# Order of copies, place of a bias table and place of a norm's sums in a 2-layer hybrid encoder step

### Which function is being tuned?

```python
def swiglu(x, w_gate, w_up, w_down):
    return (jax.nn.silu(x @ w_gate) * (x @ w_up)) @ w_down
...
for layer in range(DEPTH):
    x = x + FFN_RES * swiglu(rms_norm(x, ffn_norm1), ffn1_w_gate, ffn1_w_up, ffn1_w_down)
    h = rms_norm(x, mix_norm)
    y = mla_mixer(h, ...) if layer < N_A_LAYERS else (sink attention over shared K/V, with bias) @ swa_w_o
    x = x + y
    x = x + FFN_RES * swiglu(rms_norm(x, ffn_norm2), ffn2_w_gate, ffn2_w_up, ffn2_w_down)
...
def sink_attention(q, k, v, bias, valid, sinks):
    s = jnp.einsum('bnqgrd,bnkgd->bngrqk', q, k) * (SWA_HEAD_DIM ** -0.5) + bias[None]
    m = jnp.maximum(jnp.max(s, axis=-1, keepdims=True), sink)
    p = jnp.exp(s - m)
    p = p / (jnp.sum(p, axis=-1, keepdims=True) + jnp.exp(sink - m))
    return jnp.einsum('bngrqk,bnkgd->bnqgrd', p, v)
```

### What was edited?

1. First units: on ScalarE the two conversions of unit 0's down weights and the third held copy go ahead of the four hides; on VectorE the block that reads this copy goes ahead of two weight sums and the four hides.
2. The bias table of the attention lies in the weight buffer (columns 4096 to 5631 of `raw`) instead of `work`. Its ten loads are issued before the parking of the residual and the later query weights; they wait for the end of the third FFN's down conversions. One weight piece of the last FFN, which lands in the table's place, waits until the table is read.
3. Last entry: the squares of the first half and their additions are spread over the slots; GpSimd's additions there leave the entry but for the last; TensorE sums them after the first step of the second half instead of the third; VectorE's order in the entry is new: first scaling and low parts, then additions.

```diff
--- before.py
+++ after.py
@@ -286,7 +286,7 @@
     w_pt = spare[:, 2048:3072].rearrange("p (e k n) -> p e k n", e=2, k=2)
     w_sbias = spare[:, 3072:3072 + KVH * SKEYS].rearrange("p (g k) -> p g k", g=KVH)
     w_stat = spare[:, 3648:3696].rearrange("p (s k) -> p s k", s=3)
-    w_bias = work[:, 1920:1920 + 8 * BAND].rearrange("p (t k) -> p t k", t=8)
+    w_bias = raw[:, 4096:4096 + 8 * BAND].rearrange("p (t k) -> p t k", t=8)
     w_p = [t.rearrange("p (r k) -> p r k", r=4) for t in (work[:, 3712:3712 + 4 * (BAND + 1)], wp1[:, 0:4 * (BAND + 1)])]
     w_kc = [t.rearrange("p (b g k) -> p b g k", b=2, g=2) for t in (work[:, 0:4 * SKEYS], work[:, 4 * SKEYS:8 * SKEYS], spare[:, 0:4 * SKEYS])]
     w_vc = [[work[:, 4484:4740], work[:, 4740:4996]], [work[:, 1600:1856], work[:, 3456:3712]],
@@ -568,6 +568,8 @@
             sp.wait_ge(d_lo, 2 * QUADS * i)
         for e in range(4):
             sp_piece(sp, i, 0, plain_raw(e))
+        if i == 3:
+            sp.wait_ge(b_s, NW)
         sp_piece(sp, i, 0, 4)
 
     def sp_second(sp, i):
@@ -870,15 +872,15 @@
         act_hold(act, i, 1, 0, 2)
         act_silu(act, i, 1, (0, 0))
         factor_hi(8)
+        act_down(act, i, 0, 0)
         act_combos(act, i, "t4")
+        act_hold(act, i, 1, 0, 4)
+        act_down(act, i, 0, 1)
         factor_hi(9)
         act.wait_ge(b_lo, 20 * (i + 1))
         for mh in PLAIN_AT:
             act_hide(act, i, 0, mh, None, PLAIN_AT)
-        act_down(act, i, 0, 0)
-        act_hold(act, i, 1, 0, 4)
         factor_hi(10)
-        act_down(act, i, 0, 1)
         act_silu(act, i, 1, (1, 0))
         act_silu(act, i, 1, (1, 1))
         factor_hi(11)
@@ -1166,10 +1168,10 @@
         dve_turned(dve, i, "t4")
         dve_sum(dve, i, 1, 1, ("s1", "s3"))
         dve_combos(dve, i, "t4")
+        dve_block(dve, i, 1, 0, (1, 1))
         dve_sum(dve, i, 1, 1, ("s2", "s4"))
         for mh in PLAIN_AT:
             dve_hide(dve, i, 0, mh, None, PLAIN_AT)
-        dve_block(dve, i, 1, 0, (1, 1))
         low(9)
         low(10)
         dve_block(dve, i, 1, 0, (0, 1))
@@ -1233,7 +1235,7 @@
 
     def pool_enter(pool, i):
 
-        for d in range(1, DT):
+        for d in range(1 if i == 1 else DT - 1, DT):
             norm_add(pool, N_FFN[i], d, 0)
             if i == 1 and d == 2:
                 pool_plain(pool, i, 0)
@@ -1826,8 +1828,6 @@
                 for d in (2 * k, 2 * k + 1):
                     norm_square(act, s, d, 1)
         elif i == 3:
-            for d, h in BY_HALF[0:DT]:
-                norm_square(act, s, d, h)
             act_std(act, s, 0)
             act_combos(act, i, "b11")
             for d in range(3):
@@ -1876,31 +1876,26 @@
         def out(d):
             dve_out(dve, base + DT + d + 1, psa[:, 2 + d % 2, :], d, 1, 1.0)
         dve.wait_ge(back_h[1], 16)
-        for d in range(3):
-            out(d)
+        out(0)
         dve_rstd(dve, s, 0)
-        dve.wait_ge(out_mm, base + DT + 2)
-        for d in range(2):
+        out(1)
+        for d in range(DT):
             dve_scaled(dve, 3, d, 0)
-        out(3)
-        for d in range(2, 6):
-            dve_scaled(dve, 3, d, 0)
-            dve_combo(dve, 3, "b11", d - 2, d - 1)
-            if d % 2:
-                out(4 + (d - 2) // 2)
-        norm_add(dve, s, 1, 1)
-        norm_add(dve, s, 2, 1)
-        for d in range(6, DT):
-            dve_scaled(dve, 3, d, 0)
-            dve_combo(dve, 3, "b21", d - 6, d - 5)
+            if d >= 2:
+                dve_combo(dve, 3, "b11" if d < 6 else "b21", (d - 2) % 4, (d - 2) % 4 + 1)
+            if d in (2, 4, 7):
+                out({2: 2, 4: 3, 7: 4}[d])
+        for k in (2, 3):
+            dve_combo(dve, 3, "b21", k, k + 1)
+        for p in range(1, 4):
+            norm_add(dve, s, p, 1)
+        out(5)
+        for p in range(4, 6):
+            norm_add(dve, s, p, 1)
         out(6)
-        for p in range(3, 5):
-            norm_add(dve, s, p, 1)
-        dve_combo(dve, 3, "b21", 2, 3)
-        dve_combo(dve, 3, "b21", 3, 4)
+        norm_add(dve, s, 6, 1)
         out(7)
-        for p in range(5, DT):
-            norm_add(dve, s, p, 1)
+        norm_add(dve, s, 7, 1)
         dve_rstd(dve, s, 1)
 
     def dve_enter0(dve):
@@ -2183,7 +2178,7 @@
         for i in range(DT, N_OUT):
             for k in range(DT):
                 pe_out_step(pe, i, k)
-            if i == DT + 2:
+            if i == DT:
                 pe_norm_sum(pe, N_FFN[3], 0)
 
     def pe_value_rows(pe):
@@ -2266,7 +2261,10 @@
             for j in groups_in(Q_STEPS, t):
                 if j >= DT - FIRST_QUERIES:
                     window_hi(act, "swao", j - (DT - FIRST_QUERIES))
+            for j in groups_in(O_STEPS, t - 1) if t else ():
+                norm_square(act, N_FFN[3], *BY_HALF[j])
         s_heads_hi(NSW - 1)
+        norm_square(act, N_FFN[3], *BY_HALF[DT - 1])
 
     def pair(out, s):
 
@@ -2320,6 +2318,8 @@
                 new_keys(1)
             if t >= NW and t % 2 == NW % 2 and t < NW + 4:
                 new_keys((t - NW) // 2 + 2)
+            for j in groups_in(O_STEPS, t - 1) if t else ():
+                norm_add(pool, N_FFN[3], j, 0)
 
     def dve_window(dve):
         dve_rstd(dve, N_SWA, 0)
@@ -2556,14 +2556,7 @@
         sp.wait_ge(stored, 32)
         sp.wait_ge(p_mm, 3 * PRODUCTS * SEVENS)
         sp.dma_start(kv, a["kv_out"]).then_inc(kv_back, 16)
-        for h in range(2):
-            sp.wait_ge(n_sq, sq_base(N_SWA) + DT * (h + 1))
-            sp.wait_ge(n_lo, 16 * PLAIN_OF[N_SWA] + DT * (h + 1))
-            sp.dma_start(park[:, h, :], xs[:, lot(h, DT * HT)]).then_inc(park_h[h], 16)
-        for j in range(4, DT):
-            window_load(sp, "swaq", j)
-
-        sp.wait_ge(n_std, 2 * (SUM_OF[N_SWA] + 1))
+        sp.wait_ge(d_lo, 2 * QUADS * 3)
         sp.wait_ge(bias_out, 16)
         rows = lambda t, n: t[:, CHUNK - 1:CHUNK - 1 + n * (RELS - 1)].rearrange("t (q w) -> q t w", w=RELS - 1)
         for b in range(2):
@@ -2574,6 +2567,13 @@
             for b2 in range(2):
                 first = b2 * HD + r * SQ
                 sp.dma_start(w_sbias[first:first + SQ, :, :], rows(heads, SQ)[:, :, 0:SKEYS]).then_inc(wb_in, 16)
+        for h in range(2):
+            sp.wait_ge(n_sq, sq_base(N_SWA) + DT * (h + 1))
+            sp.wait_ge(n_lo, 16 * PLAIN_OF[N_SWA] + DT * (h + 1))
+            sp.dma_start(park[:, h, :], xs[:, lot(h, DT * HT)]).then_inc(park_h[h], 16)
+        for j in range(4, DT):
+            window_load(sp, "swaq", j)
+
         for j in range(DT):
             window_load(sp, "swao", j)
 
```

### Where does the old version spend its time?

The page is one execution under the profiler, slowest core; times in us unless marked ns, Lnnn a source line. Parts: engine busy times, 40 slices in busy tenths (PEclk is TensorE's granted clock), DMA queues, the critical chain, the costliest instruction groups (busy, mean ns, idle before and its releaser), DMA issues.

```text
span 2522.2 us, 43717 instructions
## 1 busy us (share of the span) xinstructions
PE 2358.2 (93%) x15486; PEld 2232.6 (89%) x15486; DVE 1732.3 (69%) x2866; ACT 1014.8 (40%) x2150; POOL 826.6 (33%) x527
## 2 busy tenths in 40 slices
PE   6899999998999989999997899999979988999997
PEld 6899999887665979999997899999978888999996
DVE  6877777656357287777768677777656477777775
ACT  3433333423246243333334333333346434333334
POOL 2333333354101323333325233333343023333333
PEclk8999999999999999999998899999989999999998
DMA  4122222244242212222211222222231311222221
GB/s 145 60 100 75 75 75 80 96 144 162 91 140 80 72 42 80 76 75 100 75 67 42 99 74 100 75 75 75 88 126 45 108 43 70 90 75 75 80 78 43
DMA packets 73033, 212.46 MB, mean 84 GB/s; under 512 B 7825, under 2 KB 22193, under 8 KB 71889
## 3 DMA queue, kind: packets, MB, share of 16 engines
q1 hardware_dynamic: 72912, 210.86, 23.6%
HBM read 192.53 MB, written 18.30 MB: 84 GB/s over the span
## 4 chain that ended last, share of the span: by engine, by line
PE 73%; DVE 13%; issue 6%; ACT 4%; POOL 2%; DMA 1%; SPq 0%; DVEq 0%; ACTq 0%; POOLq 0%
PE psa L638 22%; PE psb L414 8%; PE psb L638 8%; PE psb L416 8%; PE psb L415 8%; DVE wa L991 4%; PE psa L414 3%; PE psa L415 3%; PE psa L416 3%; DVE comb L1098 1%; PE psb L1551 1%; DVE xn L1092 1%; PE psa L1684 1%; DVE raw L981 1%; PE psa L1520 1%
## 5 line engine op out<-in xcount | busy, mean ns | idle before, releaser
L638 PE MATMUL psa<-comb,wa 128*128 128x320 f32 x5280 | 835.1, 311 | 35.8 <-ACT work L771 28.9
L638 PEld LDWEIGHTS psa<-comb,wa 128*128 128x128 f32 x5280 | 796.4, 190 | 37.2 <-issue 37.2
L922 POOL TENSOR_TENSOR wa<-raw,wa 128x512 fp32r<-128x512 f32 x240 | 339.4, 1415 | 1068.8 <-ACT wa L740 1068.8
L414 PE MATMUL psb<-acts,wb 128*128 128x320 f32 x1408 | 445.5, 316 | 34.1 <-DVE xs L1030 32.9
L415 PE MATMUL psb<-acts,wb 128*128 128x320 f32 x1408 | 438.8, 312 | 0.0
L416 PE MATMUL psb<-acts,wb 128*128 128x320 f32 x1408 | 438.6, 311 | 0.0
L1030 DVE SCALAR_TENSOR_TENSOR xs<-psb,xs 128x320 f32<-128x320 f32 x720 | 329.5, 483 | 112.9 <-PE psb L416 112.7
L771 ACT ACTIVATE work<-psa 128x320 f32<-128x320 f32 x240 | 105.0, 438 | 634.2 <-PE psa L638 627.3
L740 ACT ACTIVATE wa<-raw 128x512 fp32r<-128x512 f32 x480 | 286.3, 622 | 108.1 <-DVE raw L981 108.1
L414 PEld LDWEIGHTS psb<-acts,wb 128*128 128x128 f32 x1408 | 267.6, 190 | 48.8 <-DVE xs L1030 48.6
L991 DVE TENSOR_TENSOR wa<-raw,wa 128x512 fp32r<-128x512 f32 x240 | 296.0, 1233 | 0.0
(11 more groups left out here) (289 smaller groups left out, 3665.7 us busy)
## 6 DMA issues: line engine op xcount, KB each, us to landing
raw<-in_wf SPq DMA_DIRECT2D x264, 512.0 KB, 4.2
raw<-in_w SPq DMA_DIRECT2D x46, 512.0 KB, 5.0
work<-in_c_latT SPq DMA_DIRECT2D x8, 512.0 KB, 3.8
work<-in_c_lat SPq DMA_DIRECT2D x8, 512.0 KB, 3.6
park<-xs SPq DMA_DIRECT2D x1, 2560.0 KB, 9.5
xs<-park SPq DMA_DIRECT2D x1, 2560.0 KB, 10.4
park<-xs SPq DMA_DIRECT2D x2, 1280.0 KB, 5.5
xs<-park SPq DMA_DIRECT2D x2, 1280.0 KB, 6.0
```

What stands on the lines that cost most here:

```text
L414: nc.tensor.matmul(ps, w[0], xx[1], start=first, stop=False)
L638: last = nc.tensor.matmul(bank_of(m, j), wt[:, lot(k, P)], xx[v][:, k, :], start=(j, k, wt is hi, v) in OPENS, stop=(j, k, wt is hi, v) in ...
L922: nc.gpsimd.tensor_tensor(lo, factor(*STEADY[pos]), hi.bitcast(F32), ALU.subtract).then_inc(wl_p, 1)
```

### How fast was the old version?

| what | value |
|---|---|
| time, median of 3 | 2522.76 us |
| the profiled execution: its time | 2524.04 us |
| its span | 2522.2 us |
| PE busy | 2358.2 us, 93% |
| DVE busy | 1732.3 us, 69% |
| ACT busy | 1014.8 us, 40% |
| POOL busy | 826.6 us, 33% |
| chain that ended last | PE 73%, DVE 13%, issue 6%, ACT 4%, POOL 2%, DMA 1% |
| granted TensorE clock, mean | 0.972 |

### Did it help?

About level: a run takes 0.4% less time than it did.

| | before | after |
|---|---|---|
| time, median of 13 | 2524.34 us (2520.21 to 2527.61) | 2516.79 us (2507.76 to 2521.03) |
| ratio to before | | 0.996, 95% interval 0.9949 to 0.997 |
| the profiled execution: its time | 2524.04 us | 2507.97 us |
| its span | 2522.2 us | 2506.2 us |
| PE, DVE, ACT, POOL busy, us | 2358.2, 1732.3, 1014.8, 826.6 | 2354.9, 1733.7, 1016.0, 830.1 |

The change made the kernel 0.4% faster: the medians are 7.5 us apart where 33 were forecast, and the two profiled executions 16.0 us.

A forecast was written before the change was run, and what follows sets the result against it. TensorE, busy for 93% of the span, was taken to bound the kernel, so only its idle stretches could be won. First units 18, bias table 8 and last entry 7 make 33 us off 2522.8: about 2490 us, range 2478 to 2506.

The forecast's parts named there:

- the first units' 18 us: First unit of each of the four FFNs: third held copy ahead of the four hides saves 4.5 us each, 18 in all.
- an earlier bias table: Before the second attention scores: the table no longer holds them back, saving 8 us, not the whole 12.4 us wait.
- the last entry: Last FFN's entry: earlier norm sum and weight conversions mostly close the 5.4 us wait and slow matmuls behind it: 7 us.
- the time of the low part: First units: VectorE finishes the low part of t4 at about 2094.9, where TensorE restarts at 2098.9.
- a discount for the collision: First units: GpSimd's earlier down work slows VectorE and, with late hides, gives back part, leaving 4.5 us a unit.
- the strongest way to the other side: First units and slots: t4 as late as the copy, a dozen slots 1 us longer; about 2530 us; slower had chance 0.03.
- slots longer by 1 us each: Attention slots: squares and additions placed there lengthen a dozen of them by 1 us each.
- the weight piece behind the scores: Attention start: the queries need a weight piece that GpSimd starts only at 1866.1 and finishes near 1868.4.
- the sixteen steps behind that piece: Attention start: sixteen steps at the full rate take 7 us, so the first turn starts near 1876 instead of 1884.9.

### Why was the prediction wrong: the first units' 18 us did not come?

The forecast was 2490 us (2478 to 2506): 18 us from an earlier held copy in the four first units, 8 us from an earlier bias table, 7 us from the last entry. Measured: 2516.8 us, against 2524.3 us before.

**Main cause.** In each FFN's first unit TensorE waited for a held copy that ScalarE made behind four "hides" (the splitting of unit 0's elementwise results). The reordering moved two things ahead of the hides: this copy, and ScalarE's conversions of two down pieces. The second made GpSimd run its two subtractions of 1024 columns (5.54 us) exactly where VectorE prepares the other operand of the same product, the low part of t4 (a sum of inputs). A weight sum took 2.83 us instead of 0.68 and the low part of t4 3.69 us instead of 1.55. Its first half, behind which TensorE restarted at 83.6 us, ended at 83.4 us, where the copy had come at 83.8. TensorE's 28.9 us of waits for ScalarE became 27.5 us for VectorE.

Three runs bear this out. With GpSimd's two subtractions cut to 64 columns VectorE was back at 0.81 and 1.55 us, TensorE restarted at 79.8 us, and the profiled span fell from 2506.2 to 2487.3 us, 4.7 us for each first unit, about what the forecast had counted on; by the medians, 2496.0 against 2509.0 us on the same occasion, it is 3.2 us. With nothing left out, but the down conversions put behind the hides again, TensorE restarted at 79.1 us and then waited 3.6 us for the down pieces; the four units together gave about 0.5 us, and the time was 2508.9 us. With the reordering undone and the rest of the change kept, the kernel took 2509.8 and 2510.9 us in two measurements, against 2516.8 and 2509.0 of the whole change: the reordering gained nothing.

The Trainium skill, in "SBUF — State Buffer", section "SBUF: two separate sides", says that VectorE (with two SBUF inputs) and GpSimd contend for a pair of ports as an exclusive lock, held for a whole instruction, and that the loser blocks fully. The trace agrees: GpSimd's pair ends at 82.7 us, and VectorE's two low parts (1.55 us alone) end only at 84.2, having started at 80.5. Taken one by one, GpSimd's instructions end at 80.0 and 82.7 us, and the VectorE instruction beside each ends 0.55 and 0.67 us behind it, about its own length alone (0.68 and 0.81 us).

**The step that failed.** The forecast saw that TensorE's product needs two things, copy and low part of t4, and even that GpSimd slows VectorE (5.22 us for two short subtractions in the trace of before). But it read the time of the low part from the trace of before, in which the down subtractions ran later (from 83.6 us), and set only a discount for the collision that it did not work out. The collision took nearly the whole term: of each 4.5 us there remained 0.3 us at TensorE's restart, and of the three ahead of the attention slots 0.2 us in all was left there. The 1.2 us in the last FFN's first unit are not the reordering's: with it undone 1.0 us came there too, with 6.8 instead of 10.2 us at the lower clock in both. What the forecast had named as the strongest way to the other side, t4 as late as the copy, was half of what happened; its other half, slots longer by 1 us each, did not happen (nor were its 2530 us added up from terms): in the slots, from 1886 to 2010 us, the lead over the kernel before stayed at 7.5 us, so squares and additions inside the slots cost TensorE nothing.

**Bias table: size right, two slips that cancel.** 8 us were forecast, and the lead grew by 7.4 us there. As foreseen, the limit became the weight piece behind the scores (3.6 us of wait, ready at 1868.3 us, forecast 1868.4), so 12.4 us of wait gave less than 8. But the forecast had the sixteen steps behind that piece at the full clock, 7 us; they took 9.1 us, as the granted clock was 0.50 until 1872.6 us. And its own figures, 1884.9 less 1876, are 8.9 us, which it set down as 8; 1877.4 us was measured. That the term came out so near is in part luck.

**Last entry: right.** 7 us were forecast, and the lead grew by 7.3 us: 5.2 us are the wait of the sum of squares, down from 5.4 to 0.2 us, 1.5 us the matmuls at the lower clock behind it, which are gone, and 0.6 us come ahead of it. No run separates the table from the entry, or the four edits of the entry from each other; that the gains belong to them is read from their place in the traces.

**What the sum left out.** Table 7.4, entry 7.3 and 1.2 us in the last first unit make, with 0.2 us from ahead of the slots, the 16.1 us between the two profiled executions; the medians differ by 7.5 us only. Nine of 13 executions of the changed kernel took 8 to 13 us more than the four near 2508 us, at a mean granted clock lower by 0.001 to 0.004. Three profiles of variants, all with the same code there, show where such time goes: from about 617 us on, at the start of the latent attention of the 8 streams, TensorE is granted 0.50 of its clock instead of 1.00 for 14 to 20 us, and 23 matmuls run in 10 us instead of 48, while no wait there is longer by 1 us. With the reordering alone 9 of 12 executions lay above 2531 us, with it undone 5 of 17 lay above 2517 us, the rest below 2513. Of the kernel before 1 of 30 executions lay above 2530 us on two occasions, but 5 of 17 on a third, on another chip. So the distance between 16 and 7.5 us is very likely the clock, not work or waits; but for the changed kernel itself no profile of such an execution was taken, and why the stretch comes in one execution and not in the next was not found.

### What carries over to other kernels?

When a wait is to be taken away, list every operand of the waiting instruction and give each its time in the new order, not in the old trace. A conversion on GpSimd that is moved earlier is not free: next to it a two-input operation of VectorE took as long as GpSimd's own instruction (2.83 and 2.95 us beside two of 2.79), so look at what VectorE must deliver in that stretch. And where two operands come within 4 us of each other, moving one can take at most those 4 us off the wait; what more was won with the subtractions cut (4.2 to 5.5 us a unit) was matmuls at the full clock, 24 of them in 3.75 us instead of 5.51.

### What did the hardware show that was not expected?

TensorE can be at its lower clock (1.2 instead of 2.4 GHz) for some 20 us while its own rows show it busy throughout. With the reordering alone the row from 620 to 630 us has 10.00 of 10 us busy at a granted 0.50. Ahead of it, from 600 to 620 us, the engine was busy 6.0 and then 7.9 of 10 us, and DMA ran at 106 and then 338 GB/s. Four matmuls of the scores then took 2.13 us:

```profile
619.87 2.13 PE L1520 MATMUL psa<-work,xs 128*128 128x264 f32 x4
621.93 1.25 PE L1521 MATMUL psa<-work,kvt 32*128 32x264 f32 x2
```

In the changed kernel's profile the same four took 1.16 us:

```profile
619.12 1.16 PE L1522 MATMUL psa<-work,xs 128*128 128x264 f32 x4
620.21 0.71 PE L1523 MATMUL psa<-work,kvt 32*128 32x264 f32 x2
```

There the engine had been busy 6.4 and 8.6 of 10 us ahead, hardly another picture. Two other profiles are closer still, in the columns stretch, busy us of PE, PEld, DVE, ACT and POOL with instruction counts, granted clock, DMA share and GB/s: first the variant with the down conversions behind the hides, then the changed kernel measured again.

```profile
600.00:616.00 16.00, 9.94 (x67) 8.48 (x65) 10.74 (x26) 3.75 (x9) 4.45 (x7) 1.00 0.58 196
620.00:630.00 10.00, 10.00 (x23) 5.42 (x23) 2.03 (x5) 3.01 (x6) 1.58 (x3) 0.50 0.34 123
```

```profile
600.00:616.00 16.00, 9.94 (x62) 7.85 (x60) 9.12 (x25) 3.75 (x9) 2.84 (x6) 1.00 0.69 239
620.00:630.00 10.00, 10.00 (x47) 6.18 (x46) 3.82 (x9) 4.76 (x10) 2.82 (x5) 1.00 0.27 86
```

TensorE was busy 9.94 of the 16 us ahead in both, at the full clock; then one fell to half the clock and the other kept the full one. So the engine's busy time in these rows does not tell which it will be. The Trainium skill, in "TensorE: Matmul & The Clock Gate", section "What's actually happening", says that the throttled state is the default and that activity releases it. The two levels agree with the traces; what these executions lacked in activity, with the engine's rows full, no run here shows. One such stretch costs 6 to 10 us (the lag behind the kernel before grew by 6.4 us in the shortest of the three, 14 us long, and by 9.6 us in each of the two of 20 us), as much as the 7.5 us between the two medians, so two profiles should be compared matmul by matmul before a difference of 0.4% is put down to the code.
